# Squares of a projection's output tiles: seven summed by VectorE, then two products with ones instead of eight

### What is the reference?

```python
D_MODEL = 1024; SEQ = 256; CTX_LEN = 256

def rmsnorm(x, g):
    xf = x.astype(jnp.float32)
    y = xf * lax.rsqrt(jnp.mean(xf * xf, axis=-1, keepdims=True) + NORM_EPS)
    return (y * g.astype(jnp.float32)).astype(x.dtype)

# trunk_layer, for both layers (the context only in the first)
    out = merge_branches(z, y_mla, y_pool, y_gla, w_branch_mla, w_branch_pool, w_branch_gla, w_out)
    x = x + gate * rmsnorm(out, post_g)

# second_block
    mixed = (g_rwkv * o_rwkv + g_s5 * o_s5) @ w_out[l]
    x = x + rms_norm(mixed, norm_mix_post[l])
    h = rms_norm(x, norm_ffn_pre[l])
    f = conv_ffn(h, ffn_w_up[l], ffn_conv_w[l], ffn_conv_b[l], ffn_w_down[l])
    x = x + rms_norm(f, norm_ffn_post[l])
```

### What was edited?

For each projection VectorE adds the squares of tiles 1 to 6 onto that of tile 0, each as soon as ScalarE has written it. TensorE then multiplies ones by that sum, and by the square of tile 7, in one group of two products behind the last tile. The semaphore that counts the summed squares has two increments now, one by VectorE behind its last add and one by TensorE behind its last product.

```diff
-            (summed, s0), (rooted, r0) = shared("squares_summed", 1), shared("rooted", 1)
+            (summed, s0), (rooted, r0) = shared("squares_summed", 2), shared("rooted", 1)
...
-            def square_product(pe, m):
-                pe.wait_ge(by_act, a0 + m + 1)
-                blocks.product(pe, ps[:, total, 0:T], const("ones"), sq[:, m, :], m == 0, m == KD - 1, summed if m == KD - 1 else None)
+            def square_products(pe):
+                pe.wait_ge(summed, s0 + 1)
+                blocks.product(pe, ps[:, total, 0:T], const("ones"), sq[:, 0, :], True, False)
+                pe.wait_ge(by_act, a0 + KD)
+                blocks.product(pe, ps[:, total, 0:T], const("ones"), sq[:, KD - 1, :], False, True, summed)
...
                     blocks.mark("tile", f0 + m)
-                    if m:
-                        square_product(pe, m - 1)
-                square_product(pe, KD - 1)
+                square_products(pe)
...
-                act.wait_ge(summed, s0 + 1)
+                act.wait_ge(summed, s0 + 2)
...
             def vector(dve):
+                for m in range(1, KD - 1):
+                    dve.wait_ge(by_act, a0 + m + 1)
+                    ins = dve.tensor_tensor(sq[:, 0, :], sq[:, 0, :], sq[:, m, :], ALU.add)
+                    if m < KD - 2:
+                        steps["dve"](ins)
+                ins.then_inc(summed, 1)
                 dve.wait_ge(rooted, r0 + 1)
```

### What did one profiled run look like?

One profiled execution on the slowest core, in us unless ns is written; L12 is line 12 of the kernel. 1 busy time (PEld: TensorE's weight loads), 2 busy tenths in 40 slices (PEclk: granted clock), 3 DMA queues, 4 the chain that ended last, 5 costly groups with the idle time before them and its releaser, 6 DMA issues.

```text
span 1541.0 us, 24544 instructions
## 1 busy us (share of the span) xinstructions
PE 1376.8 (89%) x10288; PEld 1153.1 (75%) x10288; DVE 846.5 (55%) x1213; ACT 639.2 (41%) x1004; POOL 733.2 (48%) x512
## 2 busy tenths in 40 slices
PE   5798899999999999698899899978799888799997
PEld 1654688777777787383787789968688777799996
DVE  2567515431424340657577557479898644598801
ACT  3535322433322323446334554747421123555542
POOL 0520044323212644050696758738644204499983
PEclk8899999999989999799999999989899999999998
DMA  8320123244334432030334335525222134266552
GB/s 340 121 68 14 41 87 101 101 172 142 137 111 175 150 96 82 28 122 16 111 122 137 110 111 157 157 96 177 71 86 71 53 97 124 96 181 189 179 178 82
DMA packets 49118, 180.79 MB, mean 117 GB/s; under 512 B 5488, under 2 KB 6512, under 8 KB 48624
## 3 DMA queue, kind: packets, MB, share of 16 engines
q1 hardware_dynamic: 48864, 177.13, 35.6%
q10 hardware_dynamic: 144, 2.10, 0.3%
HBM read 178.16 MB, written 1.05 MB: 116 GB/s over the span
## 4 chain that ended last, share of the span: by engine, by line
PE 67%; DVE 19%; ACT 5%; DMA 4%; issue 3%; POOL 2%; SPq 0%; ACTq 0%; DVEq 0%
PE ps L368 17%; PE ps L370 16%; PE ps L369 16%; PE ps L372 16%; DMA panels<-weights 3%; DVE work L1838 2%; POOL panels_r L412 1%; ACT panels_hi L402 1%; POOL panels_r L413 1%; PE ps L959 1%; DVE work L1280 1%; DMA const_sb<-constants 1%; DVE small L1007 1%; DVE work_r L1283 1%; DVE work L802 1%
## 5 line engine op out<-in xcount | busy, mean ns | idle before, releaser
L412 POOL TENSOR_TENSOR panels_r<-panels,panels_hi 128x512 fp32r<-128x512 f32 x254 | 373.0, 1468 | 787.1 <-ACT panels_hi L402 785.7
L369 PE MATMUL ps<-h_sb_r,panels_hi 128*128 128x256 f32 (+1 forms) x1408 | 452.0, 321 | 0.0
L402 ACT ACTIVATE panels_hi<-panels 128x1024 fp32r<-128x1024 f32 x254 | 267.5, 1057 | 412.1 <-PE ps L370 236.0
L413 POOL TENSOR_TENSOR panels_r<-panels,panels_hi 128x512 fp32r<-128x512 f32 x254 | 373.4, 1470 | 0.0
L368 PE MATMUL ps<-hi_sb_r,panels_hi 128*128 128x512 f32 (+1 forms) x784 | 278.6, 355 | 27.9 <-DVE h_sb_r L683 14.0
L369 PEld LDWEIGHTS ps<-h_sb_r,panels_hi 128*128 128x128 f32 x1408 | 275.7, 196 | 17.7 <-issue 0.7
L370 PE MATMUL ps<-hi_sb_r,panels_r 128*128 128x512 f32 (+1 forms) x784 | 272.9, 348 | 0.0
L368 PE MATMUL ps<-h_sb_r,panels_hi 128*128 128x256 f32 x624 | 183.6, 294 | 12.3 <-DVE h_sb_r L664 7.6
L368 PE MATMUL ps<-work_r,panels_hi 128*128 128x256 f32 (+1 forms) x560 | 182.7, 326 | 11.7 <-POOL panels_r L413 7.6
L368 PEld LDWEIGHTS ps<-hi_sb_r,panels_hi 128*128 128x128 f32 x784 | 152.9, 195 | 53.6 <-DVE h_sb_r L683 15.3
L370 PE MATMUL ps<-h_sb_r,panels_r 128*128 128x256 f32 x624 | 178.9, 287 | 0.0
(11 more groups left out here) (325 smaller groups left out, 1814.7 us busy)
## 6 DMA issues: line engine op xcount, KB each, us to landing
panels<-weights SPq DMA_DIRECT2D x328, 512.0 KB, 3.6
x_sb<-x_in SPq DMA_DIRECT2D x1, 2048.0 KB, 8.5
x_sb<-x_in ACTq DMA_DIRECT2D x1, 2048.0 KB, 9.6
const_sb<-constants SPq DMA_DIRECT2D x1, 1216.0 KB, 11.0
out<-x_sb SPq DMA_DIRECT2D x2, 512.0 KB, 3.1
vec_sb<-vectors SPq DMA_DIRECT2D x1, 725.0 KB, 12.3
small<-c_in SPq DMA_DIRECT2D x1, 8.0 KB, 1.8
```

Source lines behind the costliest of these rows:

```text
L369: pe.matmul(o, lhsT.hi, rhs.lo, start=False, stop=False)
L402: act.activation(panels_hi[:, m:m + PANEL * P], panels[:, n:n + PANEL * P], ACT.Copy).then_inc(panel_rounded, 1)
L412: pool.tensor_tensor(panels_r[:, at:at + half], panels[:, at:at + half], panels_hi[:, m:m + half], ALU.subtract)
L413: pool.tensor_tensor(panels_r[:, at + half:at + 2 * half], panels[:, at + half:at + 2 * half], panels_hi[:, m + half:m + 2 * half], ALU.su ...
```

### What were the times without the change?

| what | value |
|---|---|
| time, median of 3 runs | 1546.7 us (1545.67 to 1548.7) |
| profiled execution: span in the trace | 1541.0 us |
| TensorE matmul busy | 1376.8 us (89%) |
| TensorE weight load busy | 1153.1 us (75%) |
| VectorE busy | 846.5 us (55%) |
| GpSimd busy | 733.2 us (48%) |
| ScalarE busy | 639.2 us (41%) |
| chain that ended last: TensorE, VectorE, ScalarE | 67%, 19%, 5% |

### What happened to the run time?

New time over old: 0.9941, so faster.

The kernel with the change took 1534.95 us (median of 4 runs, 1531.85 to 1537.87) against 1546.18 us before (4 runs): ratio 0.9941, 95% interval 0.9921 to 0.9961. A second comparison on another occasion (10 runs against 19) had medians of 1536.61 and 1543.55 us and gave 0.9947, interval 0.9926 to 0.9968. By these ratios the change saves 9.1 and 8.2 us, and the two intervals together run from 4.9 to 12.2 us; the medians themselves are 11.2 and 6.9 us apart.

The account below looks back on a forecast made before the run. TensorE was taken to bound three of the four projections, ScalarE the second. Savings of 5.3 + 2.6 + 2.6 + about 0.3 us, 10.8 us, less some 0.3 us for disturbed splits, gave 1536.2 us, range 1533.5 to 1541.0.

Parts of the forecast that it names:

- The price of a product: Float32 product with ones on TensorE: 0.44 us extra at 256 columns, 0.88 us estimated at 512, six removed per projection.
- The second projection: ScalarE, also computing sine tables, paces this stretch, so only about 0.3 us of its 2.6 us saving counts.
- The adds: 24 VectorE adds hide under tile times of 3 us or more; each may delay the weight split by up to 0.47 us.
- the pass that the forecast drew on: A VectorE pass of 1.80 us beside a GpSimd pass of 1.74 us, against 1.27 us each in the first window.
- The tail: After each projection: keeps its length, as the first remaining product runs while ScalarE squares the last tile.
- Its sum: Four projections: 5.3 + 2.6 + 2.6 us and about 0.3 us from the second, 10.8 us, less some 0.3 us.
- The forecast of 10.5 us: Whole kernel: 10.8 us saved on the path less some 0.3 us for disturbed splits, giving 1536.2 us.

### Why was the prediction right, and what it left out?

**The main cause.** The kernel became faster, by 9.1 us in the first comparison (ratio 0.9941) and 8.2 us in the repeated one (0.9947), because 18 float32 products of 256 columns and 6 of 512 with ones no longer stand in TensorE's queue in the four projections, and in three of these TensorE's queue is what the end waits for. The stretch from the first scaled tile to the root fell by 5.5, 0.0, 2.6 and 2.5 us, in the program's order. With the products removed and the VectorE adds left out as well, it fell by the same amounts, to 0.1 us (ratio 0.9962, 0.994 to 0.9983); with the adds put in and the eight products kept, no stretch grew and the time did not change (ratio 1.001, 0.9979 to 1.004).

**The price of a product.** Forecast 0.44 us at 256 columns, read from the distance of the starts around one, and 0.88 us at 512 as twice that. Measured 2.6 / 6 = 0.43 and 5.5 / 6 = 0.92 us. The reading by starts is what made this right: the two records of a product together show 0.60 us, part of it beside the next product.

**The second projection.** It was forecast to give 0.3 of its 2.6 us, as ScalarE was busy 25.33 of 28.40 us there. It gave 0.0: between the two starts ScalarE is busy 26.7 of 26.9 us. With ScalarE's sine tables moved behind the root in both kernels the stretch went from 24.7 to 22.2 us, so the saving is there and ScalarE hides it.

**The adds.** Forecast to hide, with up to 0.47 us of delay for the weight split each and 0.3 us on the path. They do hide, and the delay was much smaller: GpSimd's busy time rose by 1.7 us over all 24, in nine passes that became 0.19 us longer each; the pass that the forecast drew on had met another VectorE instruction, of twice the width. On the path none showed.

**The tail.** Forecast to keep its length. It did, 2.1 us in the last projection before and after. There and in the first, ScalarE's scale, square and table load of 1.28 us set it; in the third, which loads no table, the root waits 0.79 us for TensorE's last product in both kernels. Moving all eight products behind the last tile takes 3.1 us off the four stretches by itself, since part of them then runs beside that ScalarE work.

**What the prediction left out.** Its sum took every stretch outside the projections as unchanged, and that step failed. In each trace with two products in the third projection the norm and feed-forward stages behind it, up to the first tile of the last projection, took 1.4 to 1.9 us longer (152.0 to 152.1 against 150.2 to 150.6 us), as TensorE's granted clock stayed near one half until 10 us behind the root instead of 7. The root of the norm behind it waited 2.38 us for TensorE instead of 0.92. With eight products put back in the second and third projection the time was 150.4 us again. The Trainium skill (TensorE: Matmul & The Clock Gate, Part 1) names two states of the clock, 1.2 and 2.4 GHz; the traces agree, in that 1 us slices there show 0.50 or 1.00 with mixed ones only at the steps. A further 3 us between the second and the third projection went with two products in the first; its mechanism stays open. So of 10.6 us gained in the projections the traces give back about 5, which leaves 5.5 us, and the two spans differ by 5.3. The comparisons of time have more: 9.1 us with an interval from 6.0 to 12.2, and repeated 8.2 us with an interval from 4.9 to 11.4. A possible reason is that each trace is of a single execution, and those of the full change were above their medians: 1537.87 us against a median of 1534.95, and repeated 1539.43 against 1536.61, while that of before was 1545.67 against 1546.18. How much of the 5 us other executions give back is not shown. The forecast of 10.5 us lies in both intervals; as it had nothing for what is given back, that it came out so near is in part chance.

### What carries over to other kernels?

Small products with ones in the middle of a long run of matmuls cost their full start-to-start time on TensorE; if VectorE is idle, adding the operands first and multiplying once gives it back, but only in stages where TensorE is what the end waits for. Look for the engine with no idle time in the stage itself, not in the averages of the whole kernel. And after taking work from TensorE just ahead of a serial stretch, compare the granted clock behind it: here the next products stood at half speed for longer.

### What did the runs show that was not expected?

- The granted clock behind the third projection went with the number of products with ones ahead of it, in all nine traces. Before the root TensorE is busy at clock 1.00 in both kernels (4.6 of the last 5 us) and it idles the same 3 us behind it, yet the low stretch behind lasts about 3.5 us with eight products and 7 us with two.
- Products placed behind the last tile are partly free: eight of them took 3.62 us, and the root waited 1.41 us for them.
- VectorE and GpSimd passes that overlap slow each other unequally. The adds of 256 columns that began under a pass of the split took 0.65 to 1.37 us, and each of these 17 ended 0.27 to 0.29 us behind the end of that pass, whether it had lain under it for 0.38 or for 1.09 us; the one that met no pass took 0.43 us. The pass itself took 1.28 to 1.31 us as without an add, and only a pass that started while an add was still running took longer, 1.46 to 1.49 us.
